# Reordered handovers, longer first FFN blocks and forget rows on GpSimd in an eight-core encoder layer

### Which function is being tuned?

```python
mod = silu(c) @ w_ada + b_ada                     # 9 shifts, scales, gates
h = modulate(rmsnorm(x, g_ffn1), sh1, sc1)
x = x + 0.5 * gt1 * swiglu(h, w_ffn1_in, w_ffn1_out)
h = modulate(rmsnorm(x, g_mix), sh2, sc2)
z = h @ w_in                                      # q, k, v, f, B, C, X, GA, GC
logf = log_sigmoid(z[f] + b_f)
F = cumsum(concat([past_logf, logf]))             # enters the logits as Fq - Fk
o_attn = attention(q, k, v, F, cache)             # 16 heads of 64, causal
o_conv = B * short_conv(C * X)
m = sigmoid(GA) * o_attn + sigmoid(GC) * o_conv
x = x + gt2 * (m @ w_out)
h = modulate(rmsnorm(x, g_ffn2), sh3, sc3)
x = x + 0.5 * gt3 * swiglu(h, w_ffn2_in, w_ffn2_out)
y = rmsnorm(x, g_final)
```

### Which lines change?

Seven tiles in the first blocks; a new plan of ring slots, with two w1i loads put between the early ada loads; the output phases of both handovers take block 4 (128 tokens) ahead of block 3 and queue their modulations, which are popped one or two at a time, so that block 3 is normalised among the next products; the forget rows' chain is cut into parts put one and three steps later; the split of the rows into three bf16 parts goes from VectorE to GpSimd, its store from SyncE's queue to GpSimd's, and GpSimd's operations wait for the one before; queries of the first pair are evicted by ScalarE; the prologue has six banks for projections; the copy of cached values stands 12 steps later.

```diff
@@ Prog.op
+        if eng == "gpsimd" and s.count > 0:
+            waits = list(waits) + [(s, s.count)]
@@ early ada loads
+            if q < 2:
+                ring.pump(q + 1)
@@ split_rows (four operations, before on vector)
+            pool(lambda e: e.tensor_copy(out=HM[:, 0, 0:n], in_=Nb[:, 0:n]), [bN], [bH])
+            pool(lambda e: e.tensor_tensor(out=R[:, 0:n], in0=Nb[:, 0:n], in1=HM[:, 0, 0:n], op=ALU.subtract),
+                 [bN, bH], [bR])
...
@@ out_phase
-            for tb in range(5):
+            prev = None
+            for tb in order:
                 for mo in range(8):
                     bank = out_mm(tb, mo, wt, nk, rhs, rb(tb))
-                    if norm is not None and tb > 0 and mo == 0:
-                        n_stats(tb - 1)
+                    if norm is not None and prev is not None and mo == 0:
+                        n_stats(prev)
+                        modq.extend([lambda k=k, t=prev: norm(t, k) for k in range(8)])
                     out_evict(tb, mo, bank, gate_ap, gate_buf)
                     if norm is not None:
                         n_sq(tb, mo)
-                        if tb > 0:
-                            for k in MODS_AT.get(mo, []):
-                                norm(tb - 1, k)
+                        if mo > 0:
+                            pop_mods(2 if tb < 4 else mo % 2)
+                prev = tb
...
+            if order is MID:
+                pop_mods(8)
@@ first FFN
-        JB1 = 6
+        JB1 = 7
-        PRE = [[[], [], many("sq", 0, 4), many("sq", 4, 8), [("stats", 0)] + many("mod", 0, 4), many("mod", 4, 8)],
-               [many("sq", 0, 4), many("sq", 4, 8), [("stats", 0)], many("mod", 0, 3), many("mod", 3, 6),
-                many("mod", 6, 8)]]
+        PRE = [[[], [], many("sq", 0, 4), many("sq", 4, 8), [("stats", 0)] + many("mod", 0, 2), many("mod", 2, 5),
+                many("mod", 5, 8)],
+               [many("sq", 0, 4), many("sq", 4, 8), [("stats", 0)], many("mod", 0, 2), many("mod", 2, 5),
+                many("mod", 5, 8), []]]
@@ first handover
-        S_BANKS, O_BANKS, P_BANKS = [0, 1, 2], [3, 4], [5, 6, 7]
+        S_BANKS, O_BANKS, P_BANKS = [0, 1, 2], [3, 4], [5, 6, 7, 0, 1, 2]
@@ f_block: its parts
+            later(1, logits)
+            later(3, sums)
-            P.dma("sync", lambda e: e.dma_start(out=fd[:, :, t0:t0 + n].rearrange("r h t -> h r t"),
+                P.dma("gpsimd", lambda e: e.dma_start(out=fd[:, :, t0:t0 + n].rearrange("r h t -> h r t"),
@@ cache_loads
-            vec(lambda e: e.tensor_copy(out=vc_ext[:, :, :, :, 0:64], in_=VST), [B_vst], [B_vc])
+            later(12, lambda: vec(lambda e: e.tensor_copy(out=vc_ext[:, :, :, :, 0:64], in_=VST), [B_vst], [B_vc]))
@@ prologue of attention
-        for tb in (0, 1, 2):
-            run_units(wrap(k_units(0, tb)))
-            if tb == 0:
-                f_block(0)
-            run_units(wrap(v_units(0, tb)))
-            if tb > 0:
-                f_block(tb)
-        flush()
-        n_stats(4)
-        for k in range(8):
-            n_mod(4, k, 1, 3)
...
+        run_mods(wrap(k_units(0, 0)), 0)
+        cnt["stat"] = 0
+        n_stats(3)
+        modq.extend([lambda k=k: n_mod(3, k, 1, 3) for k in range(8)])
+        run_mods(wrap(v_units(0, 0)), 2)
+        f_block(0)
+        run_mods(wrap(k_units(0, 1)), 2)
+        f_block(1)
+        run_mods(wrap(v_units(0, 1)), 2)
+        f_block(2)
+        run_mods(wrap(k_units(0, 2)), 8)
...
+        f_block(3)
+        run_mods(wrap(v_units(0, 2)))
+        f_block(4)
+        for tb in (0, 1, 2):
+            run_mods(wrap(q_units(0, tb, True)))
         row_loads(0)
...
+        cache_loads(0)
+        run_mods(wrap(k_units(0, 3)) + wrap(v_units(0, 3)) + wrap(k_units(0, 4)) + wrap(v_units(0, 4, last=True)))
+        for tb in (3, 4):
+            run_mods(wrap(q_units(0, tb, True)))
@@ second FFN, first blocks
-        for tb in range(5):
+        for tb in MID:
             for j in range(JB2):
                 ffn_in("w2i", j, tb)
                 if tb == 0 and j == 0:
-                    n_stats(4)
-                    for k in range(8):
-                        n_mod(4, k, 2, 6)
+                    n_stats(3)
+                    modq.extend([lambda k=k: n_mod(3, k, 2, 6) for k in range(8)])
+                pop_mods(2)
```

More of the change, by code:

```diff
@@ L225, in add, with pump @@
         self.plan.append((key, slot, src, n))
-    def pump(self):
-        while self.at < len(self.plan):
+    def pump(self, upto=None):
+        while self.at < (len(self.plan) if upto is None else upto):
             key, slot, src, n = self.plan[self.at]
@@ L336, in build_program @@
         fx = lambda off, n: RX[0:16, (2 * CH + off) // 4:(2 * CH + off) // 4 + n]
-        FT1, FT2, FLF, FR = fx(0, 512), fx(2048, 512), fx(4096, 512), fx(6144, 512)
+        FT1, FT2, FR = fx(0, 512), fx(2048, 512), fx(6144, 512)
+        FLFS = [fx(4096, 512), RX[0:16, 13312 // 4:13312 // 4 + 512]]
         FFB = [fx(8192, 512), fx(10240, 512)]
@@ L410, in plan_wo @@
                          w[j0 * 128:(j0 + nj) * 128, :].rearrange("(j p) n -> p j n", p=128), 1024 * nj)
-        for j in range(7):
+        for j in range(8):
             plan_j("w1i", w1i, j, j)
[L414 to L418, removed]
+        plan_ada(2, [0, 1, 2, 3])
+        plan_j("w1i", w1i, 8, 4)
         plan_j("w1i", w1i, 9, 5)
-        plan_j("w1i", w1i, 10, 6)
-        plan_wo("w1o", w1o, 0, [7, 0, 1, 2, 3, 4])
+        plan_ada(3, [6, 7, 0, 1])
+        plan_j("w1i", w1i, 10, 2)
+        plan_wo("w1o", w1o, 0, [3, 4, 6, 7, 0, 1])
         plan_j("w1i", w1i, 11, 5)
[L423 to L428, removed]
-        plan_j("w1i", w1i, 15, 5)
[L430 to L434, removed]
+        plan_j("w1i", w1i, 12, 2)
+        plan_ada(4, [3, 4, 6, 7])
+        plan_j("w1i", w1i, 13, 0)
+        plan_ada(5, [1, 5, 2, 3])
+        plan_j("w1i", w1i, 14, 4)
+        plan_ada(6, [6, 7, 0, 1])
+        plan_j("w1i", w1i, 15, 5)
+        plan_ada(7, [2, 3, 4, 6])
+        plan_j("w1i", w1i, 16, 7)
+        plan_ada(8, [0, 1, 5, 2])
+        for j_, s_ in ((17, 3), (18, 5), (19, 2), (20, 7), (21, 4)):
+            plan_j("w1i", w1i, j_, s_)
+        plan_wo("w1o", w1o, 1, [0, 1, 6, 3, 5, 2])
+        aslots = [7, 4, 6, 3, 5, 2]
         for c in range(8):
@@ L438, in build_program @@
         for q in range(4):
-            ring.add(("wout", q), [2, 3, 4, 5][q],
+            ring.add(("wout", q), [6, 3, 5, 2][q],
                      w_out[q * 256:(q + 1) * 256, :].rearrange("(j p) n -> p j n", p=128), 2048)
-        sl = [6, 7, 0, 1]
-        seq = []
+        cyc = [7, 4, 0, 1, 6, 3, 5, 2]
         nxt = 0
[L444 to L453, removed]
+        for half in range(2):
+            for j in range(half * 11, half * 11 + 11):
+                plan_j("w2i", w2i, j, cyc[nxt % 8])
+                nxt += 1
+            plan_wo("w2o", w2o, half, [cyc[(nxt + q) % 8] for q in range(6)])
+            nxt += 6
         def mm(items, reads, writes, skip=False):
@@ L538, in build_program, with split_rows, pool @@
         B_fcd = []
[L540 to L547, removed]
+        def split_rows(Nb, n, R, HM, bN, bR, bH):
+            def pool(fn, reads, writes):
+                return P.op("gpsimd", fn, reads=reads, writes=writes)
+            pool(lambda e: e.tensor_copy(out=HM[:, 0, 0:n], in_=Nb[:, 0:n]), [bN], [bH])
+            pool(lambda e: e.tensor_tensor(out=R[:, 0:n], in0=Nb[:, 0:n], in1=HM[:, 0, 0:n], op=ALU.subtract),
+                 [bN, bH], [bR])
+            pool(lambda e: e.tensor_copy(out=HM[:, 1, 0:n], in_=R[:, 0:n]), [bR], [bH])
+            pool(lambda e: e.tensor_tensor(out=HM[:, 2, 0:n], in0=R[:, 0:n], in1=HM[:, 1, 0:n], op=ALU.subtract),
+                 [bR, bH], [bH])
         def cached_sum(s, hf):
@@ L555, in body @@
                 vec(lambda e: e.tensor_tensor_scan(
-                    out=cF[hf], data0=ONESF[0:16, :], data1=cA[hf], initial=init, op0=ALU.mult, op1=ALU.add),
+                    out=cF[hf], data0=ONESF[0:16, :], data1=cA[hf], initial=init, op0=ALU.mult, op1=ALU.subtract),
                     [B_tw[5], B_cA[hf], B_cF[0]], [B_cF[hf]])
@@ L684, in out_evict, with pop_mods, out_phase @@
                     [PBB[bank], gate_buf, XB[mo][tb]], [XB[mo][tb]])
-        MODS_AT = {2: [0], 3: [1, 2], 4: [3], 5: [4, 5], 6: [6], 7: [7]}
-        def out_phase(wt, nk, rhs, rb, gate_ap, gate_buf, norm=None, after_x=None):
-            for tb in range(5):
+        modq = []
+        def pop_mods(m):
+            for _ in range(m):
+                if modq:
+                    modq.pop(0)()
+        MID = (0, 1, 2, 4, 3)
+        def out_phase(wt, nk, rhs, rb, gate_ap, gate_buf, norm=None, after_x=None, order=range(5)):
+            prev = None
+            for tb in order:
                 for mo in range(8):
                     bank = out_mm(tb, mo, wt, nk, rhs, rb(tb))
-                    if norm is not None and tb > 0 and mo == 0:
```

(143 more changed lines are left out.)

### Where does the old version spend its time?

How to read it: one execution, slowest core, us unless ns; L and a number is a source line. 1 busy time by engine, 2 the same in 40 slices (tenths; PEclk the granted TensorE clock), 3 DMA queues, 4 the chain that set the end, 5 groups by cost and what they waited for, 6 DMA issues and landing times.

```text
span 2065.1 us, 35298 instructions; the slowest of 8 cores (2038.3 to 2065.1 us)
## 1 busy us (share of the span) xinstructions
PE 1850.7 (90%) x13132; PEld 985.1 (48%) x13360; DVE 793.4 (38%) x1457; ACT 767.4 (37%) x1486; POOL 90.6 (4%) x171
## 2 busy tenths in 40 slices
PE   1588999999996479999998999899898999999997
PEld 0234444554443246565655556565444444544443
DVE  0334113322256545454544444454372222322246
ACT  1454110111254246555555556556473110011132
POOL 2000100110000000000000000000000000000000
PEclk9987889999998789999999999999999999999998
DMA  9501850494124123131323222230613211042013
GB/s 196 146 4 21 131 82 1 72 161 75 26 123 109 41 48 85 33 76 32 84 45 77 53 55 73 45 76 12 179 41 57 42 26 21 13 81 41 16 42 133
DMA packets 42422, 137.91 MB, mean 67 GB/s; under 512 B 5504, under 2 KB 8080, under 8 KB 39152
## 3 DMA queue, kind: packets, MB, share of 16 engines
q0 software_dynamic: 25168, 80.78, 23.9%
q1 hardware_dynamic: 17088, 54.86, 7.4%
HBM read 180.18 MB, written 36.22 MB: 105 GB/s over the span
## 4 chain that ended last, share of the span: by engine, by line
PE 81%; DVE 7%; issue 4%; ACT 4%; DMA 4%; DVEq 0%; POOL 0%; ACTq 0%; SPq 0%; POOLq 0%
PE pb L462 77%; PE pb L460 3%; DMA wsall<-w1i 2%; DVE tw L630 2%; ACT H L472 1%; DMA RX<-xs 1%; ACT tw L472 1%; ACT L472 1%; DVE RX L681 1%; PE pb L1209 1%; ACT scr L472 1%; ACT RX L472 1%; DMA scr<-vc 0%; ACT RG L472 0%; DVE tw L1100 0%
## 5 line engine op out<-in xcount | busy, mean ns | idle before, releaser
L462 PE MATMUL pb<-H,wsall 128*128 128x512 bf16 (+1 forms) x5569 | 1166.3, 358 | 117.6 <-ACT H L472 33.0
L462 PEld LDWEIGHTS pb<-H,wsall 128*128 128x128 bf16 x5760 | 522.6, 100 | 630.4 <-issue 220.6
L472 ACT ACTIVATE tw<-pb 128x512 bf16<-128x512 f32 (+3 forms) x320 | 169.7, 533 | 710.2 <-PE pb L462 703.0
L472 ACT ACTIVATE RG<-pb 128x512 bf16<-128x512 f32 (+3 forms) x688 | 345.9, 532 | 220.1 <-PE pb L462 192.7
L462 PE MATMUL pb<-RG,wsall 128*128 128x512 bf16 (+1 forms) x2046 | 387.5, 349 | 9.9 <-DVE RX L681 7.4
L667 DVE TENSOR_TENSOR RG<-pb,tw 128x512 bf16<-128x512 f32 (+1 forms) x218 | 132.9, 611 | 524.6 <-PE pb L462 489.6
L462 PEld LDWEIGHTS pb<-RG,wsall 128*128 128x128 bf16 x2080 | 187.5, 98 | 208.8 <-issue 15.6
L462 PE MATMUL pb<-RX 68*128 68x512 bf16 (+3 forms) x640 | 218.3, 352 | 3.7 <-DMA RX<-fd 3.7
L460 PEld LDWEIGHTS pb<-RX,RG 128*128 128x128 bf16 x2176 | 140.2, 98 | 108.6 <-issue 9.8
L681 DVE SCALAR_TENSOR_TENSOR RX<-pb,DER,RX 128x512 f32<-128x512 f32 (+1 forms) x192 | 113.0, 595 | 195.9 <-PE pb L462 188.0
L460 PE MATMUL pb<-RX,RG 128*128 128x65 bf16 x2176 | 170.7, 194 | 3.2 <-ACT RG L472 2.5
(11 more groups left out here) (97 smaller groups left out, 688.3 us busy)
## 6 DMA issues: line engine op xcount, KB each, us to landing
wsall<-w_in POOLq DMA_DIRECT2D x32, 512.0 KB, 6.8
wsall<-w_ada POOLq DMA_DIRECT2D x28, 512.0 KB, 10.7
wsall<-w1i POOLq DMA_DIRECT2D x22, 512.0 KB, 14.7
wsall<-w2i POOLq DMA_DIRECT2D x22, 512.0 KB, 10.2
RX<-xT SPq DMA_DIRECT2D x4, 2048.0 KB
xs<-RX SPq DMA_DIRECT2D x4, 2048.0 KB
kT<-RX SPq DMA_DIRECT2D x32, 256.0 KB
vo<-RX SPq DMA_DIRECT2D x32, 256.0 KB
```

The costliest lines, as they stand in the source:

```text
L462: ins = e.matmul(o, lhsT=l, rhs=r, start=st, stop=sp)
L472: return P.op("scalar", lambda e: e.activation(out=out, in_=in_, func=func, **kw), reads=reads, writes=writes)
```

### How long did it take before?

| | |
|---|---|
| median of 3 runs | 2050.28 us (2049.62 to 2053.96) |
| profiled execution, span of its slowest core | 2067.02 us, 2065.1 us |
| TensorE (PE) busy | 1850.7 us, 90% |
| VectorE (DVE), ScalarE (ACT), GpSimd (POOL) busy | 793.4, 767.4, 90.6 us |
| chain that ended last | PE 81%, DVE 7%, issue 4%, ACT 4%, DMA 4%; the load of w1i alone 2% |
| PE busy and granted clock, 0 to 60 us | 12.83 us, 1.00 |
| the same, 120 to 200 us | 65.22 of 80 us, 0.78 |
| the same, 200 to 300 us | 98.07 of 100 us, 0.81 |
| the same, 620 to 700 us (first handover) | 47.36 of 80 us, 0.79 |
| the same, 1520 to 1600 us (second handover) | 68.85 of 80 us |

### What happened to the run time?

The edit saved 4.5% of the run time.

The changed kernel takes 1959.53 us (median of 4 runs, 1957.45 to 1960.46) against 2050.8 us for the kernel before: a ratio of 0.9551 with a 95% interval of 0.9535 to 0.9568, 91 us less. The forecast was 1984 us, with 1962 us as the lower end of its range. Executions in which one die ran visibly slower are left out of all comparisons; of one experiment only two executions remain.

A forecast was written before the change was run, and what follows sets the result against it. TensorE, busy for 90% of the span, sets the time, so only its standstills or lowered clock can be won: 15 + 8 + 35 + 8 + 2 - 2 = 66 us, 2050 - 66 = 1984 us, between 1962 and 2014 us.

The forecast's parts named there:

- the start: Start and first FFN blocks: shorter waits for H and an earlier first product, about 15 and some 8 us, forecast 23.
- the attention loop: Loop from first score product to w_out: only the later copy of cached values was priced, 2 us gained.
- the first handover: First FFN to attention: freeing VectorE's and ScalarE's queues takes back 35 of about 51 us, part of it as clock.
- the query copy's wait: TensorE's wait of 5.0 us for the query copy, counted among the first handover's waits.
- the later copy of cached values: Attention loop: copying cached values later frees VectorE, said not to be the limit; 2 us gained.
- loading two w1i tiles: Start: with two w1i tiles between ada tiles, three quarters of the first products run before the last load lands; some 8 us.
- the seventh tile in each first block: First FFN blocks: one more tile to hide the normalisation behind; about 15 of 33 us of waits for H back.
- the 51 us of waits: First handover: TensorE's waits for key, value and query copies, row load and modulation, about 51 us, 35 taken back.
- GpSimd's serial chain: First handover: row chain and queue may delay attention, a loss of 55 us there, about 2075 us; chance of slower 0.05.
- The second handover and the end: Second handover about 8 us gained by the short block; final norm's last modulations about 2 us lost.
- the waits that the short block was to hide: Second handover: waits of 9.1 and 1.9 us, hidden by the short block ahead of the last full one; about 8 us.
- 2 us were forecast as lost: End: the final norm's last four modulations now run behind the last products, about 2 us lost.

### Why was the prediction wrong?

The direction was right, and so was where the start would gain, but 91 us were won where 66 were forecast (1959.5 us against a forecast of 1984), and the time fell 2.5 us under the range. The term that failed is the attention loop. That the miss is no larger is luck: the loop gave much more than forecast, the first handover less.

**The attention loop: forecast 2 us, measured 26 to 36 us by core, 5 of them the query copy's wait that the forecast had under the first handover.** The prediction said that the later copy of cached values frees VectorE, "which is not the limit", and it gave no price at all to the other change in the loop, the transposes of the sample streams put five steps behind their scaling in place of two. The two together are the main cause of the outcome being larger than forecast, and the largest single gain of the change: with both put back the kernel took 1988.6 us, 29 us more than with the change, and its loop was again as long as before (722.6 us on one core, against 723.3 before and 696.0 after). The waits of TensorE in the kernel before show the transposes' part plainly: eight waits, 17.7 us, of a transpose for the scaling on VectorE just ahead of it. The copy's part is hidden there. With only the copy put back at once, TensorE stood 13.1 us for evictions queued behind a VectorE that waited for the values, and 18 us were lost; with only the transposes put back, 27 us; with both, 29 us. Each wait covers the other, so removing the transposes' wait alone wins about 11 us (1988.6 to 1978.0) and moving the copy alone no more than 2 us (1988.6 to 1986.8, less than the spread of the runs). Together they won 29 us. So 2 us was a fair price for the copy by itself; what the sum lacked is the transposes, and that the copy becomes the limit once their wait is gone. The products also ran slower: with the transposes put back TensorE's busy time in the loop was 8 us longer for the same products.

The Trainium skill, "TensorE: Matmul & The Clock Gate", section "What's actually happening", says that the array runs at full clock, 2.4 GHz, only while it is kept busy and at half of it otherwise. The trace agrees in kind: with both parts put back the granted clock is 1.00 from 770 to 775 us, and 0.60, a mean of the two levels, in the 4.3 us right after a wait of 2.54 us.

**The start: forecast 23 us, measured 24.** On a core that never held the clock of 0.81 (see below) the first product of w1o came at 282.0 us before and at 257.5 us after. That the sum fits is luck, as the sizes of the two parts were changed round: loading two w1i tiles (input weights of the first FFN) between the ada tiles (weights of the modulation) was put at 8 us and is worth 17 (undone alone: 1976.1 us), since the first products start at 33 instead of 48 us and the lead is kept up to the first product of w1o; the seventh tile in each first block was put at 15 us and is worth 5 (undone alone: 1964.8 us). Undoing it lengthened the waits for the next block's normalised input by 12.5 us (24.3 to 36.8), so part of them is made up for later.

**The first handover: forecast 35 us, measured 22, or 27 with the query copy's wait of 5.0 us, which came behind the first score product.** Most of the 51 us of waits went as said, but a new wait of 26.9 us stands before the first score product. Its main cause is not GpSimd's serial chain by itself, which the prediction feared, but what was queued behind it. SyncE issued its transfers in the order of the program; the loads of forget rows, which wait for GpSimd's chain until 652.6 us, were put ahead of the last key and value stores. The stores went out from 658.0 us on, their buffers stayed taken, and ScalarE stood 24.5 us with the last evictions. With only those loads issued behind the stores the kernel took 1945.5 us, 14 us less than with the change, and the first score product came at 654.8 in place of 671.9 us. The loads of rows behind the feared chain are the next limit, a wait of 10.7 us.

**The second handover and the end: forecast 6 us net, measured 8**, but not by the waits that were named. The wait of 6.9 us, a Silu queued behind the modulations of the short block, went (0.3 us are left); the waits that the short block was to hide, 9.1 and 1.9 us, measured 7.9 and 3.1. The longest, 6.5 us, is for an update of x that waits for x to be reloaded, which the order of blocks does not move. At the end 2 us were forecast as lost, and on balance nothing was: from TensorE's last product to the end it took 7 us before and 10 after, but that product's own wait, for the squares of the last block, fell from 6.15 to 3.22 us, so that from the last output product to the end it took 14.1 us before and 13.9 after.

**What stays open.** On one core the stages add up to 82.6 us (start 24.5, first FFN -2.5, first handover 22, loop 30, the rest 8.6), which is the whole difference between that core's two executions, 2040.5 and 1957.9 us. The timed difference of the slowest cores, 91 us, is 8 more, and these were not isolated. The profiled execution of before took 2067 us, 17 above the timed median, and in it six of eight cores held a clock of 0.81 from about 142 to 305 us, also with TensorE busy throughout; at the first product of w1o that parts a core at 300.5 us from one at 282.0 us. With three parts of the start put back as before (the order of the first weight loads, blocks of six tiles, the split of the cached forget rows on VectorE; 1983.6 us) no core showed it, so it was not counted as a gain. It may well lie in the timed executions of before too: their cores' mean clocks run from 0.945 to 0.970, where in that profile the six cores with 0.81 have 0.941 to 0.956 and the two others 0.963 and 0.969, and in 12 of the 16 compared the slowest core is one at 0.956 or below, while no compared execution of the changed kernel or of its variants has a core under 0.964. A mean does not tell the stretch, so this is not shown, and what would have caused it is open.

### What carries over to other kernels?

Two waits on the same stretch can cover each other: undo them one by one and together before giving a part its price, and expect less from removing only one. Look for a transfer that waits on a long chain ahead of transfers that free buffers in the same queue; here the order of issue alone was worth 14 us. Count an engine that is idle most of the time as a cost if what stands behind its wait feeds the engine that sets the end.
